# The head of a decoder layer: order of the loads of x, of the first eight xBC units and of the z weights

## What was changed

- Ring and x: tile 1 of x waits until the sixth w_ada block is in, tiles 2 and 3 until the first w_xbc block is in; the third w_xbc block waits for tile 2 of x. The small sample inputs are issued after x. The w_z loads come last.
- PSUM and order on TensorE: `UB` gives the first four units all eight banks (and again the second four); the first eight units are done tile by tile, four units each, instead of unit by unit. The sample columns of the channel blocks 8 to 11 are all done at unit 8.
- Scaling: tiles 0 and 1 of u are scaled first; tiles 2 and 3 are scaled between evictions (ScalarE ahead of units 2 and 3, VectorE ahead of the taps of units 1 and 2). The sample work of VectorE is done ahead of the taps of unit 6.
- z half-chunks start at unit 9 instead of unit 10. The load of w_ada block 8 moves from unit 8 to unit 9 on GpSimd, and that of the last w_xbc block from unit 6 to unit 9.

```diff
@@ -234,7 +234,9 @@
         wcol = lambda slot, kk, cc: slot[:, kk * 256 + cc * 128:kk * 256 + cc * 128 + 128]
         cvslot = lambda k, i: RG[:, (3 * (k % 2) + i) * 1024:(3 * (k % 2) + i + 1) * 1024]
         adslot = lambda n: RG[:, 8192 - (n % 2) * 2048:10240 - (n % 2) * 2048]
-        ZN = [0] * 10 + [2] * 10 + [3] * 4
+        ZN = [0] * 9 + [2] * 11 + [3] * 2 + [2] * 2
+        UB = [2 * (u % 4) if u < 8 else 2 * (u % 2) for u in range(24)]
+        bank_before = lambda u: max([v for v in range(u) if UB[v] == UB[u]], default=None)
         zfrom = lambda u: sum(ZN[:u])
 
         Xt = [r3(wf(o, 4096), 512) for o in (0, 4096, 12288, 8192)]
@@ -311,26 +313,44 @@
                     last = pe.transpose(out=pbb[6][0:48, c * 128:(c + 1) * 128], in_=tsp[i][:, 8 * half + c, :, :].rearrange("p s h -> p (s h)"), identity=identb[:])
                 last.then_inc(p_one, 1)
 
-            for u, (kx, h) in enumerate(UNITS):
+            def x_tile(u, i):
+                kx, h = UNITS[u]
+                n, cc, t = xidx[kx // 2], kx % 2, 2 * h + i
+                if i == 0 and bank_before(u) is not None:
+                    pe.wait_ge(pre_ok, bank_before(u) + 1)
+                return mm(pe, pb[UB[u] + i], [(wcol(ring[n % 5], kk, cc), Uv[:, kk, t * 512:(t + 1) * 512]) for kk in range(8)])
+
+            def x_samples(kx, dst):
                 n, cc = xidx[kx // 2], kx % 2
+                mm(pe, dst, [(wcol(ring[n % 5], kk, cc), Uv[:, kk, T:NTOK]) for kk in range(8)]).then_inc(mm_xs, 1)
+
+            pe.wait_ge(modv, 2)
+            for h in range(2):
+                for i in range(2):
+                    pe.wait_ge(u_act, 3 * (2 * h + i + 1))
+                    pe.wait_ge(u_dve, 5 * (2 * h + i + 1))
+                    for u in range(4 * h, 4 * h + 4):
+                        if h == 0 and i == 0 and u % 2 == 0:
+                            pe.wait_ge(*ring_ok(8 + u // 2))
+                        last = x_tile(u, i)
+                        if i == 1:
+                            last.then_inc(mm_x, 1)
+
+            for u in range(8, 24):
+                kx, h = UNITS[u]
+                n = xidx[kx // 2]
                 pe.wait_ge(*ring_ok(n))
-                for i in range(2):
-                    t = 2 * h + i
-                    if u in (0, 4):
-                        pe.wait_ge(u_act, 3 * (t + 1))
-                        pe.wait_ge(u_dve, 5 * (t + 1))
-                    if u >= 2 and i == 0:
-                        pe.wait_ge(pre_ok, u - 1)
-                    last = mm(pe, pb[2 * (u % 2) + i], [(wcol(ring[n % 5], kk, cc), Uv[:, kk, t * 512:(t + 1) * 512]) for kk in range(8)])
-                last.then_inc(mm_x, 1)
-                if h == (1 if kx >= 8 else 0):
-                    if u == 4:
-                        pe.wait_ge(us_ok, 2)
-                    dst = pb[5][:, (kx - 8) * 16:(kx - 7) * 16] if kx >= 8 else pb[7][:, kx * 16:(kx + 1) * 16]
-                    mm(pe, dst, [(wcol(ring[n % 5], kk, cc), Uv[:, kk, T:NTOK]) for kk in range(8)]).then_inc(mm_xs, 1)
+                x_tile(u, 0)
+                x_tile(u, 1).then_inc(mm_x, 1)
+                if u == 8:
+                    pe.wait_ge(us_ok, 2)
+                    pe.wait_ge(pre_ok, 8)
+                    for k in range(8, 12):
+                        x_samples(k, pb[5][:, (k - 8) * 16:(k - 7) * 16])
+                if h == 0:
+                    x_samples(kx, pb[7][:, kx * 16:(kx + 1) * 16])
                 if u == 8:
                     pe.wait_ge(d_wdt, 16)
-                    pe.wait_ge(modv, 2)
                     for c in range(16):
                         mm(pe, pb[6][:, c * 16:(c + 1) * 16], [(Uv[:, kk, c * 128:(c + 1) * 128], wdt[:, kk, :]) for kk in range(8)])
                     mm(pe, pb[6][0:16, 256:272], [(wdt[:, kk, :], Uv[:, kk, T:NTOK]) for kk in range(8)]).then_inc(p_one, 1)
@@ -673,14 +693,15 @@
             A(ea[:], vecs[:, V_ALB:V_ALB + 16], AF.Exp).then_inc(c_act, 1)
             A(eah[:], vecs[:, V_ALH:V_ALH + 1], AF.Exp).then_inc(c_act, 1)
 
-            act.wait_ge(modv, 2)
-            for i in range(4):
+            def u_tile(i):
                 act.wait_ge(d_xin[i], 16)
                 for kk in range(3):
                     A(Uv[:, kk, i * 512:(i + 1) * 512], xin3[i][:, kk, :], AF.Identity, scale=mod[:, 8 + kk, 0:1], bias=mod[:, kk, 0:1]).then_inc(u_act, 1)
+
+            act.wait_ge(modv, 2)
+            u_tile(0)
+            u_tile(1)
             act.wait_ge(v_zero, 2)
-            act.wait_ge(u_act, 12)
-            act.wait_ge(u_dve, 20)
 
             def silu_of(u):
                 kx, h = UNITS[u]
@@ -705,11 +726,16 @@
             for u, (kx, h) in enumerate(UNITS):
                 if u >= 21:
                     seg_out(u - 21)
+                if u in (2, 3):
+                    u_tile(u)
+                if u == 8:
+                    act.wait_ge(u_act, 12)
+                    act.wait_ge(u_dve, 20)
                 act.wait_ge(mm_x, u + 1)
                 if earlier(u) is not None:
                     act.wait_ge(tap, 3 * earlier(u) + 3)
                     act.wait_ge(pl_t, earlier(u) + 1)
-                A(pre[SLOT[u]][:, 3:1027], PS[:, (u % 2) * 1024:(u % 2 + 1) * 1024]).then_inc(pre_ok, 1)
+                A(pre[SLOT[u]][:, 3:1027], PS[:, UB[u] * 512:UB[u] * 512 + 1024]).then_inc(pre_ok, 1)
                 act.wait_ge(pre_ok, u + 1)
                 if h == 1:
                     act.wait_ge(pl_h, sum(1 for _, g in UNITS[:u + 1] if g == 1))
@@ -1001,15 +1027,20 @@
                 ts(diagD[:, k, :], ident, vecs[:, V_DCH + k:V_DCH + k + 1])
 
             wk = lambda j, k0, k1: bc(vecs[:, V_SCW + j * 12 + k0:V_SCW + j * 12 + k1].unsqueeze(2), [128, k1 - k0, NS])
-            dve.wait_ge(d_smp, 32)
-            tt(xcs, stsc[:, 0], wk(0, 0, 12), ALU.mult).then_inc(v_cs, 1)
-            for j in (1, 2):
-                dve.wait_ge(v_cs, 2 * j - 1)
-                tt(cstmp, stsc[:, j], wk(j, 0, 12), ALU.mult).then_inc(v_cs, 1)
-                dve.wait_ge(v_cs, 2 * j)
-                tt(xcs, xcs, cstmp, ALU.add).then_inc(v_cs, 1)
-            dve.wait_ge(v_cs, 5)
-            tt(xcs, xcs, bc(vecs[:, V_SCB:V_SCB + 12].unsqueeze(2), [128, 12, NS]), ALU.add).then_inc(v_cs, 1)
+            def samples_first():
+                dve.wait_ge(d_smp, 32)
+                tt(xcs, stsc[:, 0], wk(0, 0, 12), ALU.mult).then_inc(v_cs, 1)
+                for j in (1, 2):
+                    dve.wait_ge(v_cs, 2 * j - 1)
+                    tt(cstmp, stsc[:, j], wk(j, 0, 12), ALU.mult).then_inc(v_cs, 1)
+                    dve.wait_ge(v_cs, 2 * j)
+                    tt(xcs, xcs, cstmp, ALU.add).then_inc(v_cs, 1)
+                dve.wait_ge(v_cs, 5)
+                tt(xcs, xcs, bc(vecs[:, V_SCB:V_SCB + 12].unsqueeze(2), [128, 12, NS]), ALU.add).then_inc(v_cs, 1)
+                dve.wait_ge(v_cs, 6)
+                tt(ustmp, xs[:], mod[:, 8:16, 1:17], ALU.mult).then_inc(us_ok, 1)
+                dve.wait_ge(us_ok, 1)
+                tt(Uv[:, :, T:NTOK], ustmp, mod[:, 0:8, 1:17], ALU.add).then_inc(us_ok, 1)
 
             dve.wait_ge(mm_ada, 8)
             ada = lambda c0, c1: pb[6][:, :].rearrange("p (c x) -> p c x", x=32)[:, c0:c1, 0:17]
@@ -1017,22 +1048,23 @@
             tt(mod[:, 0:8, :], ada(0, 8), badd(0, 8), ALU.add).then_inc(modv, 1)
             stt(mod[:, 8:16, :], ada(8, 16), 1.0, badd(8, 16), ALU.add, ALU.add).then_inc(modv, 1)
             dve.wait_ge(modv, 2)
-            for i in range(4):
+            def u_tile(i):
                 dve.wait_ge(d_xin[i], 16)
                 for kk in range(3, 8):
                     ts(Uv[:, kk, i * 512:(i + 1) * 512], xin3[i][:, kk, :], mod[:, 8 + kk, 0:1], mod[:, kk, 0:1], op0=ALU.mult, op1=ALU.add).then_inc(u_dve, 1)
-                if i == 0:
-                    dve.wait_ge(d_smp, 32)
-                    dve.wait_ge(v_cs, 6)
-                    tt(ustmp, xs[:], mod[:, 8:16, 1:17], ALU.mult).then_inc(us_ok, 1)
-                    dve.wait_ge(us_ok, 1)
-                    tt(Uv[:, :, T:NTOK], ustmp, mod[:, 0:8, 1:17], ALU.add).then_inc(us_ok, 1)
+
+            u_tile(0)
+            u_tile(1)
 
             d3 = lambda ap: ap.rearrange("p (c h) -> p c h", h=16)
             for u, (kx, h) in enumerate(UNITS):
                 w = lambda k: vecs[:, V_SCW + k * 12 + kx:V_SCW + k * 12 + kx + 1]
                 prb = pre[SLOT[u]]
                 c0, c1 = ctmp[u % 2]
+                if u in (1, 2):
+                    u_tile(u + 1)
+                if u == 6:
+                    samples_first()
                 dve.wait_ge(c0_ok, u + 1)
                 if u >= 2:
                     dve.wait_ge(silu, u - 1)
@@ -1426,10 +1458,11 @@
             for n in range(13):
                 if n >= 5:
                     pool.wait_ge(mm_ada, n - 4)
+                if n == 10:
+                    pool.wait_ge(d_xin[2], 16)
```

(18 more changed lines are left out.)

## The program it belongs to

```python
mod = (c @ w_ada + b_ada)[:, None, :]
sh1, sc1, g1, sh2, sc2, g2 = jnp.split(mod, 6, axis=-1)
u = x * (1 + sc1) + sh1
proj = u @ w_in        # [B | C | h] 3 x 1024, z 1024, xBC 1536, dt 16
y_conv = GroupRMSNorm(B * causal_dwconv3(C * h))
xBC = silu(causal_dwconv4(xBC) + ssm_conv_b)
dt = softplus(dt_raw + dt_bias)
y = ssd_chunked(...) + D * x;  y_ssm = GroupRMSNorm(y * silu(z), 2)
m = concat(y_conv, y_ssm) @ w_out
x = LayerNorm(ALPHA * x + (1 + g1) * m)
v = x * (1 + sc2) + sh2
x = LayerNorm(ALPHA * x + (1 + g2) * (relu(v @ w_up) ** 2 @ w_down))
```

## The kernel as it stood

| | |
|---|---|
| time before, median of 3 runs | 1168.07 us (1165.93 to 1168.73) |
| span of the profiled execution, slowest core (core 5) | 1179.6 us |
| spans of the eight cores in it | 1155.3 to 1179.6 us |
| core 3 in it | 1162.8 us, mean granted clock 0.973 |
| TensorE busy, core 5 | 1066.3 us (90%) |
| VectorE, ScalarE, GpSimd busy, core 5 | 682.0, 503.7, 454.8 us |
| chain that ended last | PE 79%, DMA 8%, DVE 4%, ACT 3% |

### Profiler output for the unedited kernel

How to read it: one execution, slowest core, us unless ns; L and a number is a source line. 1 busy time by engine, 2 the same in 40 slices (tenths; PEclk the granted TensorE clock), 3 DMA queues, 4 the chain that set the end, 5 groups by cost and what they waited for, 6 DMA issues and landing times.

```text
span 1179.6 us, 21182 instructions; the slowest of 8 cores (1155.3 to 1179.6 us)
## 1 busy us (share of the span) xinstructions
PE 1066.3 (90%) x6726; PEld 515.0 (44%) x6726; DVE 682.0 (58%) x1223; ACT 503.7 (43%) x868; POOL 454.8 (39%) x407
## 2 busy tenths in 40 slices
PE   0369999999999999987599999999999999999883
PEld 0125444444545455443244454444444444554462
DVE  0268545358888888863678845443344344335675
ACT  0167655566777777741133444003200320123455
POOL 1202001026676677653256624016363635012332
PEclk9978888899999999999799999999999999999997
DMA  9993142243445445369855065107274747300113
GB/s 222 219 195 58 54 104 81 88 100 57 84 99 101 83 83 101 72 110 209 252 128 173 3 105 104 20 11 153 65 140 99 153 83 162 56 20 1 72 73 142
DMA packets 93690, 122.03 MB, mean 103 GB/s; under 512 B 9792, under 2 KB 71360, under 8 KB 92176
## 3 DMA queue, kind: packets, MB, share of 16 engines
q0 software_dynamic: 18032, 45.33, 24.4%
q1 hardware_dynamic: 75552, 75.37, 22.0%
HBM read 139.43 MB, written 26.83 MB: 141 GB/s over the span
## 4 chain that ended last, share of the span: by engine, by line
PE 79%; DMA 8%; DVE 4%; ACT 3%; issue 3%; SPq 2%; POOL 0%; DVEq 0%; ACTq 0%; POOLq 0%
PE PS L36 72%; DMA s_RG<-w_ada 3%; DVE s_W L995 2%; DMA s_YS<-x 2%; SPq L1606 2%; PE PS L463 2%; PE PS L462 2%; DMA s_U<-w_down 1%; ACT s_U L664 1%; ACT s_W L664 1%; DMA s_W<-x 1%; DMA ncs<-s_W 1%; PE PS L417 1%; PE PS L414 1%; PE PS L472 1%
## 5 line engine op out<-in xcount | busy, mean ns | idle before, releaser
L36 PE MATMUL PS<-s_U,s_RG 128*128 128x512 bf16 (+1 forms) x1440 | 292.8, 353 | 15.2 <-ACT s_W L664 9.7
L664 ACT ACTIVATE s_W<-PS 128x512 f32<-128x512 f32 (+5 forms) x278 | 164.7, 628 | 282.3 <-PE PS L36 234.6
L995 DVE SCALAR_TENSOR_TENSOR s_W<-PS,s_mod,s_W 128x512 f32<-128x512 f32 (+1 forms) x168 | 121.0, 723 | 145.0 <-PE PS L36 132.5
L1420 POOL TENSOR_TENSOR s_W<-s_W 128x512 bf16<-128x512 f32 (+2 forms) x112 | 162.4, 1469 | 106.9 <-ACT s_W L664 99.0
L36 PE MATMUL PS<-s_YC,s_U 128*128 128x512 bf16 (+2 forms) x911 | 201.3, 360 | 2.0 <-DMA s_U<-w_out 1.2
L995 DVE SCALAR_TENSOR_TENSOR s_W<-s_W,s_vecs 128x1024 f32<-128x1024 f32 (+1 forms) x136 | 147.6, 1089 | 82.3 <-ACT s_W L664 73.4
L36 PEld LDWEIGHTS PS<-s_U,s_RG 128*128 128x128 bf16 x1440 | 120.9, 101 | 151.2 <-issue 69.5
L36 PE MATMUL PS<-s_YS,s_U 128*128 128x512 bf16 (+2 forms) x872 | 155.5, 331 | 1.4 <-DMA s_U<-w_down 1.4
L36 PE MATMUL PS<-s_YS,s_RG 128*128 128x512 bf16 (+2 forms) x792 | 140.7, 332 | 0.0
L987 DVE TENSOR_TENSOR s_W<-PS,s_W 128x512 f32<-128x512 f32 (+1 forms) x161 | 103.5, 683 | 39.6 <-PE PS L36 36.9
L36 PEld LDWEIGHTS PS<-s_YC,s_U 128*128 128x128 bf16 x911 | 83.2, 101 | 96.8 <-issue 42.5
(11 more groups left out here) (171 smaller groups left out, 1118.3 us busy)
## 6 DMA issues: line engine op xcount, KB each, us to landing
s_RG<-w_ada POOLq DMA_DIRECT2D x24, 512.0 KB, 5.2
s_W<-x SPq DMA_DIRECT2D x6, 2048.0 KB, 15.6
zd<-s_W SPq DMA_DIRECT2D x32, 256.0 KB, 2.1
s_W<-zd SPq DMA_DIRECT2D x32, 256.0 KB, 3.7
s_RG<-w_cv POOLq DMA_DIRECT2D x24, 256.0 KB, 6.1
yT<-s_W SPq DMA_DIRECT2D x3, 2048.0 KB, 6.9
s_RG<-sts SPq DMA_DIRECT2D x11, 512.0 KB, 8.3
nss<-s_RG SPq DMA_DIRECT2D x11, 512.0 KB, 8.8
```

The lines of the kernel that those rows point to most:

```text
L36: last = pe.matmul(out, lhsT=l, rhs=m, start=(i == 0), stop=(i == len(pairs) - 1))
L664: A = lambda out, in_, func=AF.Copy, **kw: act.activation(out=out, in_=in_, func=func, **kw)
L995: return dve.scalar_tensor_tensor(out=out, in0=in0, scalar=s, in1=in1, op0=op0, op1=op1, accum_out=accum)
L1420: return pool.tensor_tensor(out=out, in0=in0, in1=in1, op=op)
```

## Measured

The kernel needs nearly the same time, 0.27% less.

The changed kernel takes 1166.28 us (median), the kernel before 1169.01 us: a ratio of 0.9973, 95% interval 0.9965 to 0.9981, so 0.27% or about 3 us less. That is in the class "within 0.3%", which the forecast gave 0.13. The forecast was 1160.0 us; its range of 1153 to 1167 holds the median, but the gain is about a third of the 8 us forecast. In some executions of either kernel the cores of one die run at a lower clock; ratios, intervals and mean spans here leave these out.

The account below looks back on a forecast made before the run. Transfers set the pace of the first 100 us, with VectorE the next limit; TensorE is nearly always busy after. dt 5 to 6 us earlier plus fewer later waits summed to 6 to 9 us: 1160.0 us, between 1153 and 1167.

Parts of the forecast that it names:

- within 0.3%: Whole kernel: time differs from the kernel before by at most 0.3%; chance 0.13, against 0.80 faster and 0.07 slower.
- The pause of 10.55 us: After 32 matmuls TensorE stood 10.55 us, because ScalarE evicts nothing before the last x tile is scaled at 71.3.
- TensorE starts at about 47 instead of 53.4: Head: modulation comes at 44 to 45 us, 4 to 5 earlier, so TensorE starts at about 47.
- dt begins at about 95, 5 to 6 us earlier: Behind unit 8: dt waits for all eight evictions and the samples (94.5), so begins at about 95, 5 to 6 earlier.
- VectorE is 10 us ahead by unit 8, and that removes later waits: By unit 8 VectorE is about 10 us ahead, which removes a few of the later waits of TensorE.
- The gain of the head reaches the end: From dt on TensorE is nearly always busy, so what is gained there is expected to reach the end.
- The way to slower: Gated transfers idle the engines; tile 3 and z weights land later, waits exceed the 10.55 us removed: about 1172; slower 0.07.

Follow-up runs that it names:

- second profile: The kernel before, unchanged, profiled again as the last experiment, as two cores had a lower clock in the first profile; mean span 1163.1 and 1162.9 us in two sets.

## Afterwards

### Why the prediction was right in its direction and wrong in its size

The main cause of the small gain: the change lets the first tap of VectorE begin about 10 us earlier (64.85 against 74.80 us, core 3), but it makes the stretch from that first tap to the dt matmuls 7.6 us longer (34.5 us, from 64.85 to 99.38, against 26.9, from 74.80 to 101.71). The 34.5 and the 26.9 go with the order of work and not with the loads: with the old loads in the changed kernel the stretch is 34.8 us (75.38 to 110.15), with the new loads in the old kernel 26.9 (75.60 to 102.53).

Two things lengthen it, by 4.9 and 2.7 us. First, the taps of unit 4 start 21.8 us behind the first tap instead of 16.9 (86.64 - 64.85; before, 83.76 plus two units of 3.98, less 74.80). In the trace of the changed kernel two lanes fill these 21.8 us and end within 1.3 us of each other. VectorE has the taps of four units and, between them, two scalings of 2.37 us that used to stand in time in which it had nothing else; then it waits 1.24 us. The longer lane, which ends that wait, goes over three engines: the taps of unit 0 on VectorE (4.06 us), then a table load, the SiLU of unit 0 and the scaling of tile 2 on ScalarE (68.99 to 73.55), so that TensorE goes on at 73.91, then 40 matmuls to 84.09, as tile by tile unit 4 is complete only behind tile 2 of four units, then its eviction and first tap (84.09 to 86.47). That VectorE's own work is not all of it is shown by two runs: with 4 us of it cut (a short third tap) the 21.8 us became 21.0, with the scaling of tile 2 ahead of the first tap 20.9. Second, the block with the sample columns and dt now waits for the eviction of unit 7, one unit later than before, and for 3.4 us of sample work, which makes 12.7 us from the taps of unit 4 instead of 10.0; with the sample work moved into VectorE's idle time it was 11.4. No run took the whole 7.6 us apart.

The milestone below is the first transposes of the SSD input, at 235.19 us in the changed kernel and at 237.16 and 236.53 in two profiles of the one before (medians over the cores).

Point by point:

- *The pause of 10.55 us goes.* Right, and so was its heir: a wait of about 6 us for tile 2 was forecast, 6.36 was measured. Its nature was only half seen: with tile 2 scaled ahead of everything TensorE did not wait for it, but 2.22 and 3.47 us for the evictions of units 2 and 3, and the milestone came only 0.7 us earlier.
- *TensorE starts at about 47 instead of 53.4.* The first step that failed: 51.18 on that core. In the medians over the cores it is 50.75, against 55.17 and 53.84 in two profiles of the kernel before, a gain of 3.1 to 4.4 us and not 6.4. The modulation was ready at 45.9 on core 3, about a microsecond later than forecast, and tile 0 was scaled by 48.42. What the forecast left out is the wait for the first w_xbc block, another 2.8 us (51.18 - 48.42): SyncE, which waits for the same block before it lets tile 2 go, did so at 51.11. The block was late because tile 1 of x was let go at 34.3, when the sixth w_ada block was in, and then shared the engines with the last w_ada block and with the first w_xbc block; with the old loads TensorE stood only 2.45 us for that last w_ada block. TensorE took up the w_ada blocks before the last one 3.4 us apart (31.00, 34.38, 37.78), and the last one 6.9 us behind (44.69, a wait of 6.33 us). The page "DMA: Bandwidth & Descriptors" of the Trainium skill, section "SWDGE vs HWDGE vs iDMA", says that the two kinds of queue feed different internal queues of an engine, which serves them in turn. The trace agrees: 6.9 us with the other queue at work is twice 3.4.
- *dt begins at about 95, 5 to 6 us earlier.* The step that failed most: 99.38 on core 3, and 1.1 to 2.3 us earlier in the medians. The forecast had the end of VectorE's taps of unit 5 at 91 and of the samples at 94.5; they ended at 94.7 and 98.05. Both are late by the late start, 4.2 us on this core. The wait at the block, about 4 us by the forecast's own times, was 5.68 us. With the block moved behind unit 9, TensorE waited only 2.22 us there, but dt began where it had, and of the unit of 3.6 us that was by then done, 1.6 us reached the milestone.
- *VectorE is 10 us ahead by unit 8, and that removes later waits.* This did not follow from the forecast's own times: samples at 94.5 and three units of 4.0 us behind them end at 106.5, 4 us ahead. Measured, its taps of unit 8 ended at 109.97 against 111.65 and 110.67 in the kernel before. The idle time of TensorE behind dt went from 6.58 to 6.24 us. When the 3.4 us of sample work were moved into VectorE's idle time, the taps behind were 3.2 us earlier, but only the 1.3 us that the block itself gained reached the milestone (1.4 us): behind dt, TensorE has its own z work and hardly follows VectorE. This term of up to 3 us was nearly nil, 0.3 us of idle time.
- *The gain of the head reaches the end.* Right. With the old loads in the changed kernel the milestone came 10.3 us later than in the changed kernel, the mean span of a core over all executions was 10.1 us longer, and the kernel took 10.4 us more (1176.7 against 1166.3 us). Between the kernel before and the changed one the mean span fell by 2.3 to 2.5 us, the milestone by 1.3 to 2.0. Three variants (sample work moved to idle time, tile 2 scaled first, the block with dt moved behind unit 9) that were 0.7 to 1.6 us earlier at the milestone have mean spans shorter by 0.8 to 1.2 us; the time of the slowest core does not resolve that, as the part behind the milestone scatters from 921 to 930 us between cores.
- *The way to slower, that the gated transfers are too late.* It was the other way round. The new order of units without the new gates is 0.74% slower than the kernel before (0.58% to 0.90%): the first w_xbc block is in 3.7 us later than with them, and the second, wanted after 16 matmuls, only at 64.7 us. The new gates without the new order do not change the time (0.9996), and make the mean span 1.3 us shorter. Only together do they give 0.9973.

So the forecast of 6 to 9 us should have read, by the second profile of the kernel before: 4.4 for the start, less 2.3 for waits that grow from 9.77 to 12.04 us, and nothing for later waits. That VectorE carries much of this head is shown by the run with 1.0 us less of tap work in each of the first eight units (a part of the convolution left out): dt came 3.4 and the milestone 3.8 us earlier, more than with any rearrangement. It is not alone in it: with less to do, VectorE waited 1.87 us for an eviction that stood behind a scaling on ScalarE, and 2.50 us for one that waited for TensorE. Three queues hand on to one another, and the length of the whole is what counts.

### What to carry to other kernels

When a gate is lifted so that a stage can start earlier, count the stretch from its first instruction to the consumer anew: work that used to fill the wait (here 4.7 us of scaling and 3.4 us of sample work) may now stand inside that stretch. Check every input of the first instruction, as the one that comes last may be one that nobody was waiting for before (here the first w_xbc block, 2.8 us behind tile 0). A wait that ends on an in-order queue need not go when one item is moved to its front; the items behind it can become the next wait, here 5.7 us of 6.4. When the gain sought is smaller than the scatter of the slowest core, the mean span over all cores and executions resolves more than the time (here 0.2 to 0.4 us). An order that reuses loaded data tile by tile wants more weight blocks at once, so the loads and the order have to be changed, and measured, as a pair.

### What the runs showed of the hardware

The wait of TensorE ahead of the block with dt costs more than its 5.68 us. In the changed kernel the granted clock was 0.50, the level of 1.2 GHz, in the block behind that wait, and 0.62 in the 5.4 us behind the block (core 3); the first 16 wide matmuls there took 5.64 us, and 4.7 to 6.2 us over the eight cores, where 16 take 3.62 us at the upper level. In the kernel before, where nearly no idle time stands ahead of dt, seven of eight cores had a clock of 1.00 behind the block (second profile).

On the eighth the clock fell with no gap at all. Windows of core 3 of the kernel before (second profile), the columns from the left: stretch, length, busy time of PE, PEld, DVE, ACT, POOL, then the granted clock, the DMA share and GB/s:

```profile
101.71:105.31 3.60, 3.60 (x143) 3.54 (x140) 3.39 (x4) 2.83 (x4) 0.35 (x1) 0.99 0.61 108
105.31:108.75 3.44, 3.44 (x12) 1.24 (x10) 3.33 (x3) 2.68 (x3) 2.76 (x6) 0.51 0.22 19
```

TensorE is busy all the time, yet behind the 136 dt matmuls of 16 columns, and with 1.00 ahead of them, the clock is at 0.51, and the wide matmuls behind them run at that level: 40 matmuls took 8.90 us there, against 7.3 to 7.6 us on the other seven cores. So a block of narrow matmuls can be followed by a lower clock, but need not be; in the first profile cores 2, 3 and 7 show it (8.5 to 9.0 us) and cores 0, 1 and 6 do not. The Trainium skill, "TensorE: Matmul & The Clock Gate", Part 1, has the rule "the default state is throttled, and activity releases the throttle". The rows behind idle time agree: 0.50 in the block behind the 5.68 us. What the lower clock takes from the gain of the change is not settled: from dt to the milestone the median core takes 135.3 us in the second profile of the kernel before, and 136.2 both in the first and in the changed kernel.
